# dt and the first two channel tiles projected by pairs of h tiles as w_ada's sums arrive, and scan weights split on chip in every block

### What does this kernel compute?

```python
shift, scale, gate = split(silu(c) @ w_ada + b_ada, 3)            # w_ada 1024 x 3072
h = standardize(x) * (1 + scale) + shift                          # x 2048 x 1024
q, k, v, g_attn, z, xbc, dt_raw, g_merge = split_columns(h @ w_in, IN_WIDTHS)
y_attn = sliding_window_sink_attention(q, k, v, sinks) * silu(g_attn)
xs, B, C = split(silu(causal_depthwise_conv(xbc, conv_w) + conv_b))
dt = softplus(dt_raw + dt_bias)
y = ssd_chunked_scan(xs, dt, -exp(a_log), B, C) + d_skip * xs     # 32 heads, 4 groups, state 128
y_ssd = group_rms_norm(y * silu(z)) * norm_w
g_a, g_s = split(sigmoid(g_merge + b_merge))
out = (g_a * (y_attn @ w_br_attn) + g_s * (y_ssd @ w_br_ssd)) @ w_out
return standardize(alpha * x + gate * out) * ln_g + ln_b
```

### Which lines change?

- Start: x is loaded in four pieces, and two of its four tiles are standardised on ScalarE. w_ada's columns are reordered so that each of four loads gives shift and scale of two tiles of h. Row 0 of each is multiplied on TensorE; VectorE takes rows 1 to 7 in one chain that it keeps in PSUM; ScalarE and GpSimd no longer work on them. ScalarE makes the hi part of h tiles 0 to 5; the last two tiles of h stay in PSUM until they are split.
- Projection: dt and tile 0 are projected by pairs of h tiles as these become ready, tile 1 in two halves behind them. The transposes of dt's weights, of tile 1 and of tile 2 come later, as do the gate's rows of w_ada.
- Weights: block 0 stores no split scan weights, and every block loads the raw tile and splits it on ScalarE and GpSimd. The weights of k, v, q and the attention gate keep their earlier way through DRAM.

```diff
...
-TAKE_DT = [2] + [1] * (NB - 2) + [0]
+GATE_ROWS = {4: range(0, 4), 5: range(4, 8), 6: range(8, 12), 7: range(12, 16)}
+GATE_SUMS = {5: range(0, 3), 6: range(3, 7), 7: range(7, 11), 8: range(11, 14)}
+STAGED = 2
+TAKE_DT = [4] + [1] * (NB - 2) + [0]
...
-    key = LOADS[l]
-    return key in PRE or key[0] == "x" and key[1] > 0 and key[2:] in KEPT
...
+    return LOADS[l] in PRE
...
-ADA_ACT = ((0, 1, 2, 4),) * 3 + ((0, 1, 2),)
-ADA_DVE = ((3, 5, 6, 7),) * 3 + ((3, 4, 5, 6, 7),)
-ADA_ORDER = (0, 2, 1, 3, 4, 5)
+ADA_PE = (0,)
+ADA_DVE = tuple(range(1, 8))
...
+    if n in (3, 4, 5):
+        return {3: [], 4: TILES[1:2], 5: TILES[2:4]}[n]
+    keys = [due(n, 3 if TILES[n][1] == LAST and TILES[n][3] == 3 else 2)]
...
-                sp.dma_start(xn[:, :, :], x[T * b:T * b + T, :].rearrange("(t p) d -> p t d", p=P)
-                             ).then_inc(*x_landed.done())
+                for tt in range(NT):
+                    row = T * b + P * tt
+                    sp.dma_start(xn[:, tt, :], x[row:row + P, :]).then_inc(*x_landed[tt].done())
...
-            def store(l):
-                if l < 0 or LOADS[l][0] != "x" or LOADS[l][1] > 0:
-                    return
-                sp.wait_ge(*lo_ready.at(SPLIT[l] + 1))
-                for part, of in enumerate((w_hi, w_lo)):
-                    sp.dma_start(w_parts[KEPT[LOADS[l][2:]], part], of[:, l % SLOTS, :].bitcast(F32)
-                                 ).then_inc(*w_stored[l % SLOTS].done())
...
-            for n in ADA_ORDER[0:3]:
+            load_ada(0)
+            load(0)
+            load(1)
+            for n in range(1, 4):
                 load_ada(n)
-            load(0)
-            load_ada(ADA_ORDER[3])
-            for l in range(1, NL):
-                store(l - STORE_LAG)
+            load(2)
+            load(3)
+            for l in range(4, NL):
                 load(l)
-                if l == 3:
-                    sp.wait_ge(ada_sum, 3)
-                    sp.wait_ge(ada_summed, 3)
-                    for n in ADA_ORDER[4:6]:
+                if l == 4:
+                    sp.wait_ge(*ht_filled.at(KT))
+                    load_x(1)
+                if l == 6:
+                    sp.wait_ge(ada_sum, 4)
+                    sp.wait_ge(ada_summed, 4)
+                    for n in (4, 5):
...
+            def ada_rows(i):
+                for k in ADA_PE:
+                    pe.wait_ge(ada_landed[i][k // 2], 16)
+                pe.wait_ge(*ada_taken.at(i))
+                for t in range(4):
+                    for k in ADA_PE:
+                        pe.matmul(bank_o[:, 8 * i + t:8 * i + t + 1], ada_w[i][:, k, P * t:P * t + P],
+                                  silu_c[:, k:k + 1], start=(k == ADA_PE[0]), stop=(k == ADA_PE[-1]))
             def ada_turn(i):
-                n = ADA_ORDER[i]
+                ada_rows(i)
                 pe.wait_ge(ada_sum, i + 1)
-                ada_sums(ubank[3 - n % 2], 4 * n, th[:, i % 2, :])
-            pe.wait_ge(const_landed, 48)
-            pe.wait_ge(*xn_ready.at(NT))
-            for k in range(4):
-                turn_h(0, k, sbank[k])
-            for i in range(3):
-                ada_turn(i)
-            for k in range(4, KT):
-                pe.wait_ge(*hf_ready.at(2 * (k - 3)))
-                turn_h(0, k, sbank[k % 4])
-            ada_turn(3)
+                ada_sums(bank_o, 8 * i + 4, th[:, i % 2, :])
...
+            pair = lambda i: range(2 * i, 2 * i + 2)
+            pe.wait_ge(const_landed, 48)
+            pe.wait_ge(setup_dve, 1)
+            pe.wait_ge(*xact_ready.at(1))
+            pe.wait_ge(*xn_ready.at(NT))
+            for k in range(3):
+                first_turn(k)
+            ada_turn(0)
+            first_turn(3)
+            first_turn(4)
+            ada_turn(1)
+            project_dt(0, pair(0))
+            project(TILES[0], 0, 0, pair(0))
+            ada_turn(2)
+            first_turn(5)
+            first_turn(6)
+            project_dt(0, pair(1))
+            project(TILES[0], 0, 0, pair(1))
+            first_turn(7)
+            ada_turn(3)
+            project_dt(0, pair(2))
+            project(TILES[0], 0, 0, pair(2))
+            project(TILES[1], 0, 0, range(4))
+            project_dt(0, pair(3))
+            project(TILES[0], 0, 0, pair(3))
+            project(TILES[1], 0, 0, range(4, KT))
...
+                    if n >= STAGED:
+                        project(key, b, OWN0 - 4 if t == 1 else 0)
+                    if b == 0 and p == TAKE_DT[b]:
+                        turn_dt(b)
+                    for tile in turning(n):
+                        turn(tile)
...
+            act.wait_ge(*xbias_ready.at(1))
+            for tt in (2, 3):
+                ins = act.activation(xn[:, tt, :], xn[:, tt, :], ACT.Identity, scale=rstd[:, 0, tt:tt + 1],
+                                     bias=nmr[:, tt:tt + 1])
+            ins.then_inc(*xact_ready.done())
             split(0)
             split(1)
-            act.wait_ge(setup_dve, 8)
-            for k in range(4, KT):
-                h_full(0, k, sbank[k % 4])
-            for l in range(2, AHEAD):
-                split(l)
+            for i in range(4):
+                act.wait_ge(*adam_ready.at(i + 1))
+                for k in (2 * i, 2 * i + 1):
+                    h_full(0, k, sbank[k % 3], in_place=i == 3)
+                    if i == 3:
+                        continue
+                    act.wait_ge(*hf_ready.at(2 * k + 2))
+                    act.activation(h_hi[0][:, k, :], hf[:, k % 2, :], ACT.Copy).then_inc(*hhi_ready.done())
+                if i > 1:
+                    split(i)
...
+                if b:
+                    next_split(("dt", b))
...
+                part, last = ubank[3][:, :], th[:, i % 2, :]
                 if i >= 2 and a == 0:
                     dve.wait_ge(ada_summed, i - 1)
-                rows = ADA_DVE[i][a:b]
-                for k in rows:
-                    dve.wait_ge(ada_landed[n][k // 4], 16)
-                    if k == ADA_DVE[i][0]:
-                        ins = dve.tensor_scalar(partial, ada_w[n][:, k, :], silu_c[:, k:k + 1], None, ALU.mult)
+                for k in ADA_DVE[a:b]:
+                    dve.wait_ge(ada_landed[i][k // 2], 16)
+                    if k == ADA_DVE[0]:
+                        if i:
+                            dve.wait_ge(ada_sum, i)
+                        ins = dve.tensor_scalar(part, ada_w[i][:, k, :], silu_c[:, k:k + 1], None, ALU.mult)
                     else:
                         dve.wait_ge(ada_chain, ada_links[0])
-                        ins = dve.scalar_tensor_tensor(partial, ada_w[n][:, k, :], silu_c[:, k:k + 1], partial,
-                                                       ALU.mult, ALU.add)
-                    ins.then_inc(ada_chain, 1)
-                    ada_links[0] += 1
-                if rows[-1] == ADA_DVE[i][-1]:
-                    dve.wait_ge(*rows_summed.at(sum(len(r) - 1 for r in ADA_ACT[0:i + 1])))
-                    dve.wait_ge(ada_chain, ada_links[0])
-                    dve.tensor_tensor(partial, partial, ada_w[n][:, ADA_ACT[i][0], :], ALU.add).then_inc(ada_sum, 1)
-            def ada_half(half):
-                cols = lambda ap: ap.rearrange("p (s q t) -> p s q t", s=2, q=2)[:, :, half, :]
-                bank = ubank[3 - half]
-                dve.wait_ge(ada_summed, 2 * (half + 1))
-                dve.tensor_tensor(cols(ada[:, 0:16]), cols(bank[:, 0:16]), cols(par("b_ada", 0, 16)), ALU.add
+                        ins = dve.scalar_tensor_tensor(last if k == ADA_DVE[-1] else part, ada_w[i][:, k, :],
+                                                       silu_c[:, k:k + 1], part, ALU.mult, ALU.add)
+                    if k == ADA_DVE[-1]:
+                        ins.then_inc(ada_sum, 1)
+                    else:
+                        ins.then_inc(ada_chain, 1)
+                        ada_links[0] += 1
...
+            def ada_pair(i):
+                cols = lambda ap: ap.rearrange("p (s k) -> p s k", s=2)[:, :, 2 * i:2 * i + 2]
+                sums = bank_o[:, 8 * i:8 * i + 8].rearrange("p (r s t) -> p r s t", r=2, s=2)
+                dve.wait_ge(ada_summed, i + 1)
+                dve.tensor_tensor(cols(ada[:, 0:16]), sums[:, 0], cols(par("b_ada", 0, 16)), ALU.add
                                   ).then_inc(setup_dve2, 1)
-                dve.wait_ge(setup_dve2, 5 + half)
+                dve.wait_ge(setup_dve2, 5 + i)
+                dve.tensor_tensor(cols(ada[:, 0:16]), sums[:, 1], cols(ada[:, 0:16]), ALU.add
+                                  ).then_inc(*ada_taken.done())
+                dve.wait_ge(*ada_taken.at(i + 1))
                 for s in range(2):
-                    at = 8 * s + 4 * half
-                    ins = dve.tensor_tensor(adam[:, :, at:at + 4], ada[:, at:at + 4].unsqueeze(1).to_broadcast([P, 2 * NB, 4]),
```

(159 more changed lines are left out.)

43 lines of the change are left out of this document (13 added, 30 removed).

### What does the profiler show before the change?

How to read it: one execution, slowest core, us unless ns; L and a number is a source line. 1 busy time by engine, 2 the same in 40 slices (tenths; PEclk the granted TensorE clock), 3 DMA queues, 4 the chain that set the end, 5 groups by cost and what they waited for, 6 DMA issues and landing times.

```text
span 939.1 us, 13346 instructions; the slowest of 8 cores (929.1 to 939.1 us)
## 1 busy us (share of the span) xinstructions
PE 874.3 (93%) x4888; PEld 738.8 (79%) x4888; DVE 614.3 (65%) x1164; ACT 390.5 (42%) x711; POOL 376.2 (40%) x211
## 2 busy tenths in 40 slices
PE   0378999999999999999999999999999999899995
PEld 0357877877877877877877898888888799899995
DVE  4876785558766768776666733774775764745744
ACT  2446744443433442433442443433524523535551
POOL 1653775412224412223310573361561551534672
PEclk9678999999999999999999999999999999999998
DMA  9889966599986798886745456365464469486461
GB/s 263 270 259 329 287 216 230 158 281 319 304 262 228 246 296 310 304 287 222 233 148 181 136 177 227 115 188 191 134 206 155 146 204 313 146 265 214 130 224 45
DMA packets 63376, 207.63 MB, mean 221 GB/s; under 512 B 6192, under 2 KB 15696, under 8 KB 61776
## 3 DMA queue, kind: packets, MB, share of 16 engines
q1 hardware_dynamic: 54944, 202.56, 66.4%
q10 hardware_dynamic: 8368, 4.23, 1.7%
HBM read 165.83 MB, written 40.93 MB: 220 GB/s over the span
## 4 chain that ended last, share of the span: by engine, by line
PE 82%; DVE 8%; DMA 5%; ACT 2%; issue 2%; POOL 1%; SPq 1%; DVEq 0%; ACTq 0%
PE ubank L634 21%; PE ubank L636 20%; PE ubank L635 20%; PE bank_o L703 5%; DMA w_raw<-w_tiles 4%; PE bank_x L689 3%; PE ubank L735 2%; PE ubank L733 2%; PE ubank L734 2%; PE bank_y L801 1%; DVE th L1346 1%; DMA xn<-x 1%; PE bank_y L604 1%; DVE conv L1474 1%; PE bank_o L796 1%
## 5 line engine op out<-in xcount | busy, mean ns | idle before, releaser
L634 PE MATMUL ubank<-h_hi,w_hi 128*128 128x512 f32 (+3 forms) x944 | 347.1, 368 | 1.8 <-DVE conv L1509 1.5
L636 PE MATMUL ubank<-h_hi,w_lo 128*128 128x512 f32 (+3 forms) x944 | 336.9, 357 | 0.0
L635 PE MATMUL ubank<-h_lo,w_hi 128*128 128x512 f32 (+3 forms) x944 | 336.1, 356 | 0.0
L1908 POOL TENSOR_TENSOR w_lo<-w_raw,w_hi 128x1024 fp32r<-128x1024 f32 x88 | 210.6, 2404 | 262.3 <-ACT w_hi L960 262.2
L634 PEld LDWEIGHTS ubank<-h_hi,w_hi 128*128 128x128 f32 x944 | 178.7, 189 | 28.6 <-issue 3.1
L635 PEld LDWEIGHTS ubank<-h_lo,w_hi 128*128 128x128 f32 x944 | 178.9, 189 | 25.9 <-issue 2.6
L636 PEld LDWEIGHTS ubank<-h_hi,w_lo 128*128 128x128 f32 x944 | 178.5, 189 | 26.2
L1474 DVE SCALAR_TENSOR_TENSOR conv<-ubank,prm,conv 128x509 f32<-128x509 f32 (+2 forms) x192 | 143.7, 749 | 38.2 <-ACT hist L1115 31.9
L1110 ACT ACTIVATE conv<-ubank,prm 128x512 f32<-128x512 f32 x64 | 49.8, 778 | 206.3 <-PE ubank L636 206.3
L1918 POOL TENSOR_TENSOR pre_lo<-pre_raw,pre_hi 128x1024 fp32r<-128x1024 f32 x18 | 43.3, 2407 | 148.6 <-ACT pre_hi L969 148.6
L960 ACT ACTIVATE w_hi<-w_raw 128x1024 fp32r<-128x1024 f32 x88 | 92.1, 1054 | 25.1 <-DMA w_raw<-w_tiles 16.1
(11 more groups left out here) (239 smaller groups left out, 1317.1 us busy)
## 6 DMA issues: line engine op xcount, KB each, us to landing
w_raw<-w_tiles SPq DMA_DIRECT2D x88, 512.0 KB, 3.9
w_hi<-w_parts SPq DMA_DIRECT2D x78, 512.0 KB, 5.9
w_lo<-w_parts SPq DMA_DIRECT2D x78, 512.0 KB, 7.1
ada_w<-w_ada SPq DMA_DIRECT2D x12, 1024.0 KB, 17.4
w_parts<-w_hi SPq DMA_DIRECT2D x20, 512.0 KB, 4.0
w_parts<-w_lo SPq DMA_DIRECT2D x20, 512.0 KB, 5.5
pre_raw<-w_tiles SPq DMA_DIRECT2D x18, 512.0 KB, 5.3
w_parts<-pre_hi SPq DMA_DIRECT2D x18, 512.0 KB, 8.5
```

The source lines that it names most:

```text
L634: pe.matmul(out_ap, a_hi, m_hi, start=first, stop=False)
L635: pe.matmul(out_ap, a_hi, m_lo, start=False, stop=False)
L636: return pe.matmul(out_ap, a_lo, m_hi, start=False, stop=last)
L1908: pool.tensor_tensor(w_lo[:, l % SLOTS, 0:n], w_raw[:, l % SLOTS, 0:n], w_hi[:, l % SLOTS, 0:n].bitcast(F32), ALU.subtract).then_inc(*lo_r ...
```

### How long did it take before?

| what | value |
|---|---|
| median time | 940.24 us |
| profiled execution | 940.87 us, span of its slowest core 939.1 us |
| busy: PE, DVE, ACT, POOL | 874.3, 614.3, 390.5, 376.2 us |
| DMA | 207.63 MB, mean 221 GB/s; HBM read 165.83 MB, written 40.93 MB |
| chain that ended last | PE 82%, DVE 8%, DMA 5%, ACT 2%, issue 2%, POOL 1% |
| x of block 0 landed | 12.74 us |
| TensorE's longest waits | 23.8 us for standardised x, 21.2 us in four waits for sums of w_ada, 3.0 us for the first gated tile |
| stores of split weights, `w_parts<-w_hi` and `w_parts<-w_lo` | 20 each, 512 KB each |
| loads of split weights, `w_hi<-w_parts` and `w_lo<-w_parts` | 78 each, 512 KB each |

### What was predicted before the run?

TensorE was taken as the limit from about 100 us, so the gain had to come from the start: 940.2 - 20 (start) - 5 (earlier gate) + 1.5 (waits from splits) = 916.7 us, range 908 to 927.

### Faster or slower?

Slower: a run takes 0.81% more time than it did.

The changed kernel takes 947.16 us (median of 4, 946.55 to 948.53), against 939.68 us before (median of 4): ratio 1.0081, 95% interval 1.0063 to 1.0099. It is slower by 7.5 us, where 916.7 us were forecast.

What follows compares the result with a forecast made beforehand.

Steps and rivals of the forecast that it cites:

- The start, said to gain 20 us: Start to end of tile 1: dt's projection begins sooner, tile 1 ends near 56.5 us instead of 76.5; 20 us gained.
- The loads were to set the pace: Start: w_ada's sums are bound by loads of about 11.4 MB, landing near 40 us; TensorE's last 44 matmuls begin near 43.5.
- Another 5 us: Behind tile 2: TensorE's 3.0 us wait and low clock lost 6 us together; the earlier gate should spare about 5.
- Sixty more splits: Blocks 1 to 3: 60 splits, each some 2.8 us of GpSimd and 1 us of ScalarE, cost 1.5 us in the last block.
- The way to end slower: Blocks 1 to 3: GpSimd's splits slow VectorE's SBUF operations, 0.5 us per tile for 64 tiles; 947 us; slower 0.04.
- the transfers saved are off the path: Whole kernel: the 50 MB of transfers that go are off the path, so no gain was counted.

### Why was the prediction wrong?

The forecast was 916.7 us, and the kernel takes 947.2 instead of 939.7. The main cause is the work that the change puts on GpSimd in blocks 1 to 3: with only GpSimd's part of those splits cut from 1024 columns to 64, at the same work for TensorE, the changed kernel takes 931.1 us, 16 us less, and TensorE loses nothing over the stretch in which it otherwise loses most of its lead. GpSimd's splits hold up VectorE's operations on SBUF, TensorE waits for their results, and behind the longer waits it runs at the low clock for some microseconds. The forecast moved the time by -23.5 us and the profiled executions differ by +6.0; of these 29.5 us, 17.3 are the splits, 6.0 the gate's rows of w_ada, 5.0 a stall that stayed and 1.2 the start.

- The start, said to gain 20 us up to the end of the second channel tile, was right in mechanism and nearly in size: the first channel tile is turned at 66.56 us instead of 85.31, 18.75 us sooner (17.3 between the medians of the eight cores). VectorE's rows of w_ada fell from up to 1.76 us to 0.75 each once GpSimd no longer worked on them and the sum lay in PSUM. The loads were to set the pace and land near 40 us; VectorE last waited for one at 33.2 us, and from there its own rows set the last sum, at 45.1 us.
- Another 5 us were to come because TensorE's stall of 3.0 us before the first transpose, and the low clock behind it, would go. They did not: a stall of 2.74 us stands at the same step, and the low clock behind it lasts 3.0 us instead of 6.2. The gate of the first tile still ends behind the third tile's projection. With a new wait of 1.2 us for VectorE's `xw` the stretch from the first to the fourth turned tile takes 22.0 us, against 22.1 before. This step was wrong; its term was nothing.
- The sum had no term for the gate's rows of w_ada, whose scaling and adding moved to later tiles of block 0. TensorE asks for their sum at the same tile as before, waits 1.6 us for GpSimd, and VectorE's first part of the next h waits 5.7 us for the same additions. The granted clock is 0.57 from 120 to 128 us, and the lead falls from 18.8 to 12.8 us. With these rows scaled and added one tile earlier the drop at this place is 0.7 us instead of 6.0.
- Sixty more splits were priced at 1.5 us, from a stretch of block 0 in which TensorE was full while GpSimd was busy for 18.2 of 20 us. This is the step that failed: the price is about 19 us on the cores compared, 13.4 by 539 us and 5.4 behind it (by total times 16 us, with GpSimd's part at 64 columns, and 17 us, from the kernel at the end of this point). The stretch was no likeness. In block 0 no convolution has an edge addition, and block 1 on has one, with both inputs in SBUF, at the head of all its convolutions but four in the last block. It takes 0.16 us, and 2.32 us when it starts just behind a split of 2.39 us. A full TensorE in one stretch also says nothing of how much VectorE's slack shrinks in another. The kernel before, changed only in that it stores no split scan weights and splits them all on the chip, takes 959.0 us against 942.3, 1.018 times as long (1.0141 to 1.0218), and loses 13.6 us by 539 us, so the price doesn't hang on the new start.
- The way to end slower that the forecast had named, splits that hold up VectorE's operations on SBUF, with 947 us, is what happened, though it was priced at 0.5 us for each of 64 tiles, 32 us in all, against 19 measured, with 6 us in block 0 beside it that it lacked. That its 947 us is also the measured time is chance: 32 lost and 25 gained, where about 25 were lost and 19 gained. A chance of 0.04 was far too small for a mechanism that the rows before already showed: the same row of w_ada took 0.74 to 1.84 us, and the long ones ran beside GpSimd's additions.
- That the transfers saved are off the path was right in blocks 1 to 3 and wrong in block 0. With the stores in block 0 and the ready loads put back and the new start kept, the kernel takes 941.2 us against 942.3 of the kernel before, ratio 0.999 (0.996 to 1.0021): most of the start's gain is gone, with a wait of 10.2 us of ScalarE for a weight and a lead of 7.4 us at the eleventh tile instead of 12.8. In the old kernel a gain from leaving the stores out of block 0 did not show clearly.

That GpSimd's work as such is the cause, and not the weights it makes, is shown by idle work: in the kernel with stored weights, 52 pairs of subtractions in SBUF that nobody waits for cost 10.0 us in all (951.3 us against 941.2), and 12.4 us of lead where none was lost. What is not settled is ScalarE's share. With its part of the split cut and GpSimd's whole, the kernel took 934.2 and 938.4 us, and 5.1 us were lost by 539 us instead of 13.4. With GpSimd's part cut and ScalarE's whole, nothing was lost. VectorE was busy just as long in the kernel that lost 5.1 us as in the changed one, 424.7 and 425.4 us of 600, so the sum of its delays alone does not decide. What these runs show is that GpSimd's work is needed for the loss, and that ScalarE's microsecond decides how much of it strikes, by moving the start of GpSimd's operation or by taking slack from the convolution behind it; which of the two was not measured.

The Trainium skill, in "SBUF — State Buffer", section "SBUF: two separate sides", says that VectorE and GpSimd share a pair of SBUF ports under an exclusive lock held for the whole instruction, and that a VectorE operation with two inputs in SBUF takes part in it. The trace agrees: the edge addition ends within 0.02 us of the split that began before it, and convolution taps, which read one input from PSUM, keep their 746 to 750 ns in both kernels.

### What carries over to other kernels?

Before moving work to an engine that looks idle, list the operations of its neighbour that read and write SBUF only, and look in the trace for the same operation with two durations; the longer one is the price of an encounter, and a tiny operation at the head of a chain can pay it in full. Price such work in the stretch where it will run, not in one that lacks those operations. When a start is made faster, check what was due at a fixed place behind it (here the gate's sums and the weights in the queue), since a gain is kept only if these come earlier as well.

### What did the runs show of the hardware?

- A VectorE operation on 128x3 elements in SBUF lasted 2.32 us instead of 0.16 when a GpSimd subtraction of 128x1024 had begun 0.09 us sooner; four scans of 32x128, begun during another, took 2.87 us instead of 1.35. Scaled rows of w_ada with the sum in PSUM kept 745 to 757 ns over 20 instructions, some of them beside GpSimd's work.
- A wait of TensorE of 2.60 us cost 4.4 us of lead: matmuls behind it started 0.43 us apart, the 1.2 GHz level, and then 0.23 again, with the granted clock at 0.76 from 351 to 355 us.
- The harm does not go by the amount of work: beside 313, 346 and 349 us of GpSimd's work in 180 to 780 us, 12.4, 13.4 and 5.1 us of lead were lost by 539 us (idle work, the changed kernel, and ScalarE's part of the splits cut).
